# A hybrid block on eight cores: two runs of 32 rows per core in place of one run of 64

### What is the reference?

```python
u = rms_norm(h, g_pre); z = u @ w_in
y_a = rg_lru(causal_depthwise_conv(z[..., :D_RNN], conv_w, conv_b), ...)   # a scan along the tokens
y_b = forgetting_attention(q, k, v, log_f)     # causal, 8 heads of 128, decay from cumsum(log_f)
y_c = memory_attention(mq, mem_k, mem_v)       # 4 heads of 256 over 256 memory rows
merged = gates[0]*(y_a @ w_pa) + gates[1]*(y_b @ w_pb) + gates[2]*(y_c @ w_pc)
h = h + rms_norm(merged @ w_o, g_post)
h = h + rms_norm(square(relu(rms_norm(h, g_pre) @ w_up)) @ w_down, g_post)     # d_ff = 4096
```

### What was edited?

Each core now owns two runs of 32 tokens (RUN), 256 apart: core c has rows 32c to 32c+31 of either half of the sequence. Its window is aligned so that the early run ends at column 256 and the late one at 512. The early rows' scores are taken against the first 256 columns only (S_KEYS), and "mix" gives the early columns of the probabilities only the two key tiles that they meet. `fox_q` is ordered by run first, then head, then row. "pc" 0 and 1 move to between "wk" and "scores", the splits of `u` move ahead of the last scores and go into `uT` in place, feature-major.

Gains and biases come as tables of columns in two small DMAs on ScalarE's queue, and VectorE spreads them by transposes of 32x32 blocks whose input is repeated 32 times (`spread`): the first norm's gains at the start, the memory norm's gains and the gate biases after "split" 1, the three late gains in "branch" pa. The two matmuls and the copy of step "gain" go, and so do 13 DMAs of GpSimd. `own` is two copies, from tiles 3 and 1. TensorE gets 16 fills at the start and 4, 4 and 8 before turns 1 to 3.

```diff
-SLOTS += four("wmv") + four("wk") + four("pc") + four("wv") + four("pb") + four("wo")
+SLOTS += four("wmv") + four("wk")[:2] + four("pc")[:1] + four("wk")[2:] + four("pc")[1:] + four("wv") + four("pb") + four("wo")
-LATE_BUFFERS = {... 10: NUMBER["pc", 1] + 0.5, 11: NUMBER["pc", 1] + 0.5,
+LATE_BUFFERS = {... 10: NUMBER["pc", 2] + 0.5, 11: NUMBER["pc", 2] + 0.5,
+S_AT = (EARLY, EARLY + P, 0, P)
+S_KEYS = (T, T, EARLY, EARLY)
+S_AFTER_WK = (4, 8, 8, 8)
-FILL = {"post": 2, "first_sum": 9, "second_sum": 4, "turned": 4}
+FILL = {"start": 16, 1: 4, 2: 4, 3: 8, "post": 2, "first_sum": 9, "second_sum": 4, "turned": 4}
-STEPS = [("norm", 0), ("gain", 0), ("norm", 1), ("turn", 0), ("own", 0), ("norm", 2), ("turn", 1), ("high_low", 0), ("norm", 3)]
+STEPS = [("gain", 0), ("norm", 0), ("norm", 1), ("turn", 0), ("own", 0), ("norm", 2), ("turn", 1), ("own", 1), ("high_low", 0), ("norm", 3)]
...
-STEPS += [... ("wk", 0), ("nat_turn", "yc"), ("wk", 1), ("scores", 0), ("wk", 2), ("scores", 1)]
-STEPS += [("wk", 3), ("scores", 2), ("scores", 3)]
-STEPS += four("pc")[:2] + [("u_hl", j) for j in range(NT)]
-STEPS += [("prob_turn", b) for b in range(3)] + [("pc", 2), ("prob_turn", 3), ("pc", 3)]
+STEPS += [... ("wk", 0), ("nat_turn", "yc"), ("wk", 1), ("pc", 0), ("wk", 2), ("scores", 0)]
+STEPS += [("wk", 3), ("pc", 1), ("scores", 1), ("u_hl", 3), ("u_hl", 2), ("scores", 2), ("scores", 3), ("u_hl", 0)]
+STEPS += [("prob_turn", 0), ("prob_turn", 1), ("u_hl", 1), ("pc", 2), ("prob_turn", 2), ("prob_turn", 3), ("pc", 3)]
...
-X_TILE = (3, 0, 1, 2)
+X_TILE = (3, 1, 0, 2)
...
-                elif (name, i) == ("lru", 0):
-                    pool.wait_ge(xc_begun, 1)
-                    pool.dma_start(g_mem_all[:], gains["g_mem"].partition_broadcast(P)[:, 0]).then_inc(g_mem_landed, 16)
-                    for g in GATES:
-                        spread(gate[:, GATES.index(g)], b_gate_in[b:b + 1], bias_landed)
...
-                    pool.wait_ge(fs_done, 4)
-                    link(G.tensor_copy(u_hl[:, 0, i], u[:, i]))
+                    pool.wait_ge(fs_done, 2)
+                    link(G.tensor_copy(split_rows(0, i), natural(i)))
...
                     pool.dma_start(x_own[:], x_own_in).then_inc(late_landed, 16)
-                    for dst, row in ((g_post, "g_mix_post"), (g_pre2, "g_mlp_pre"), (g_post2, "g_mlp_post")):
-                        spread(dst, gains[row], late_landed)
...
-            for h in range(2):
-                act.dma_start(g_mix_row[...], gains["g_mix_pre"][:, h * HALF:(h + 1) * HALF]).then_inc(g_mix_landed, 16)
+            act.dma_start(g_mix_cols[:], g_mix_in).then_inc(g_mix_landed, 16)
             act.dma_start(params[:], params_in).then_inc(params_landed, 16)
+            act.dma_start(spread_cols[:], spread_in).then_inc(spread_landed, 16)
...
-                elif name == "gain":
-                    act.wait_ge(g_mix_spread, 1)
-                    A(g_mix_all[:], ps[:, GAIN_BANK:GAIN_BANK + 2]..., ACT.Copy).then_inc(g_mix_ready, 1)
...
+            def spread(dst, columns):
+                blocks = columns.shape[-1]
+                return V.transpose(dst.rearrange("p (b n) -> p b n", n=RUN), columns.unsqueeze(2).broadcast_to([P, blocks, RUN]))
...
                 if g == "pa":
+                    for n, dst in enumerate((g_post, g_pre2, g_post2)):
+                        spread(dst[:], late_cols[:, n]).then_inc(late_ready, 1)
+                    dve.wait_ge(late_ready, 3)
                     V.scalar_tensor_tensor(out=merged[:], ...).then_inc(merged_ready, 1)
...
+                elif name == "gain":
+                    dve.wait_ge(g_mix_landed, 16)
+                    spread(g_mix_all[:], g_mix_cols[:]).then_inc(g_mix_ready, 1)
+                elif name == "spread":
+                    dve.wait_ge(spread_landed, 16)
+                    spread(g_mem_all[:], g_mem_cols).then_inc(g_mem_ready, 1)
+                    for n in range(3):
+                        spread(gate[:, n], b_gate_cols[:, n]).then_inc(bias_ready, 1)
...
-                    V.tensor_copy(own[:], turned_bank(0)[:, :, P - OWN:P]).then_inc(own_ready, 1)
+                    c = RUN if i == 0 else 0
+                    V.tensor_copy(own[:, :, c:c + RUN], turned_bank(i)[:, :, P - RUN:P]).then_inc(own_ready, 1)
...
             pe.wait_ge(consts_ready, 3)
+            fill("start")
...
                 elif name == "turn":
+                    if i in FILL:
+                        fill(i)
                     turn(i)
...
-                    pe.wait_ge(fox_q_lo, 2 * i + 2)
-                    dst = ps[:, S_BANK[i]]
+                    pe.wait_ge(fox_q_lo, S_AFTER_WK[i])
+                    dst, keys, c = ps[:, S_BANK[i], 0:S_KEYS[i]], slice(0, S_KEYS[i]), slice(S_AT[i], S_AT[i] + P)
                     for k in range(KD):
-                        product(dst, lambda w: fox_q[:, w, k, i * P:(i + 1) * P], lambda w: uT[:, w, k], k == 0, False)
+                        product(dst, lambda w: fox_q[:, w, k, c], lambda w: uT[:, w, k, keys], k == 0, False)
...
-                    for j in range(NT):
-                        if i == 0:
-                            pe.wait_ge(*((u_hl_lo, j + 1) if j < NT - 1 else (u_hl_lo_pool, 1)))
-                        ins = product(ps[:, 4 + i % 4], lambda w: u_hl[:, w, j, i * P:(i + 1) * P], lambda w: fox_pT[:, w, j], j == 0, j == NT - 1)
+                    late, early, both = slice(EARLY, T), slice(0, EARLY), slice(0, T)
+                    for j, columns in ((2, late), (3, late), (0, late), (0, early), (1, both)):
+                        if i == 0 and j == 2:
+                            pe.wait_ge(ft_lo, 2)
+                            pe.wait_ge(u_hl_lo, 1)
+                        elif i == 0 and j == 3:
+                            pe.wait_ge(u_hl_lo_pool, 1)
+                        elif i == 0:
+                            pe.wait_ge(ft_lo, 4)
+                            pe.wait_ge(u_hl_lo, j + 2)
+                        ins = product(ps[:, 4 + i % 4, columns], lambda w: uT[:, w, i, j * P:(j + 1) * P], lambda w: fox_pT[:, w, j, columns], j == 2, j == 1)
```

More of the change, by code:

```diff
@@ L1029, in _ @@
                     half_gemm(number, rows_t[:, 2 * i:2 * i + 2], BANK[name], i == 0, i == 3)
-                elif name == "gain":
-                    pe.wait_ge(g_mix_landed, 32)
-                    for h in range(2):
-                        r = slice(h * OWN, h * OWN + 1)
-                        ins = mm(ps[:, GAIN_BANK + h], ones[r], g_mix_row[r], start=True, stop=True)
-                    ins.then_inc(g_mix_spread, 1)
                 elif name == "nat_turn":
@@ L1273 @@
                                                                    by_block(a["lru_lambda"][0])]
+    whole = lambda v: np.tile(v.reshape(D // RUN, RUN).T, (P // RUN, 1))
+    in_halves = lambda v: np.concatenate([np.tile(h.reshape(HALF // RUN, RUN).T, (OWN // RUN, 1)) for h in np.split(v, 2)])
     same = {
@@ L1298 @@
     r = run_bass_kernel_spmd(nc, in_maps, core_ids=list(range(NCORES)))
-    return np.concatenate([np.concatenate(np.split(r.results[core]["y"], 2), axis=1) for core in range(NCORES)])[None]
+    rows = [np.concatenate(np.split(r.results[core]["y"], 2), axis=1) for core in range(NCORES)]
+    return np.concatenate([y[half * RUN:(half + 1) * RUN] for half in range(2) for y in rows])[None]
```

143 lines of the change are left out of this document (79 added, 64 removed).

### What did one profiled run look like?

The page is one execution under the profiler, slowest core; times in us unless marked ns, Lnnn a source line. Parts: engine busy times, 40 slices in busy tenths (PEclk is TensorE's granted clock), DMA queues, the critical chain, the costliest instruction groups (busy, mean ns, idle before and its releaser), DMA issues.

```text
span 336.3 us, 5225 instructions; the slowest of 8 cores (331.9 to 336.3 us)
## 1 busy us (share of the span) xinstructions
PE 313.9 (93%) x1948; PEld 178.8 (53%) x1948; DVE 114.9 (34%) x202; ACT 104.9 (31%) x167; POOL 33.8 (10%) x52
## 2 busy tenths in 40 slices
PE   2599999999999999999899999999798999999993
PEld 0455664565446466666788846888236333333331
DVE  0852565764761746351533172211103000000001
ACT  4732438928555491321322061100023000000001
POOL 2023000203003047050000040000000000000000
PEclk9969999999999999999999999999979988888887
DMA  6999999999968699999999969929999999999950
GB/s 183 323 330 339 295 282 356 348 334 344 338 200 247 186 306 322 344 336 285 328 351 337 323 186 287 333 88 279 301 344 354 335 352 341 341 354 339 347 187 33
DMA packets 15404, 99.53 MB, mean 296 GB/s; under 512 B 1866, under 2 KB 1994, under 8 KB 4500
## 3 DMA queue, kind: packets, MB, share of 16 engines
q1 hardware_dynamic: 13680, 94.12, 85.1%
q0 software_dynamic: 832, 2.38, 2.7%
q10 hardware_dynamic: 868, 2.71, 2.4%
HBM read 98.94 MB, written 0.26 MB: 295 GB/s over the span
## 4 chain that ended last, share of the span: by engine, by line
PE 84%; DVE 7%; issue 4%; ACT 2%; DMA 1%; DVEq 0%; ACTq 0%
PE ps L947 36%; PE ps L937 11%; PE ps L938 10%; PE ps L939 10%; PE ps L954 4%; PE ps L1165 3%; PE ps L1015 2%; PE ps L1137 2%; PE ps L988 2%; PE ps L976 1%; DMA u<-x_win 1%; PE ps L1074 1%; DVE u L696 1%; DVE fox_pT L688 1%; ACT ps L527 1%
## 5 line engine op out<-in xcount | busy, mean ns | idle before, releaser
L947 PE MATMUL ps<-raw,own 128*64 128x512 f32 x160 | 38.8, 623 | 0.0
L947 PE MATMUL ps<-raw,hidden 128*64 128x512 f32 x128 | 34.4, 700 | 0.0
L947 PE MATMUL ps<-raw,u2T 128*64 128x512 f32 x128 | 33.5, 684 | 0.0
L776 DVE SCALAR_TENSOR_TENSOR xc<-ps,params,xc 128x511 f32<-128x511 f32 (+2 forms) x24 | 17.9, 748 | 30.6 <-ACT xc L590 28.9
L937 PE MATMUL ps<-uT,lru_hi 128*128 128x512 f32 x64 | 26.0, 406 | 0.0
L938 PE MATMUL ps<-uT,lru_hi 128*128 128x512 f32 x64 | 25.0, 390 | 0.0
L939 PE MATMUL ps<-uT,lru_lo 128*128 128x512 f32 x64 | 25.0, 390 | 0.0
L947 PEld LDWEIGHTS ps<-raw,own 128*64 128x64 f32 x160 | 10.6, 140 | 23.1 <-issue 23.1
L947 PEld LDWEIGHTS ps<-raw,hidden 128*64 128x64 f32 x128 | 10.3, 157 | 22.1 <-issue 22.1
L947 PEld LDWEIGHTS ps<-raw,u2T 128*64 128x64 f32 x128 | 10.0, 153 | 20.7 <-issue 20.5
L450 POOL TENSOR_TENSOR lru_x<-lru_x,lru_t 128x512 f32<-128x512 f32 x8 | 10.1, 1290 | 80.6 <-ACT lru_t L640 80.6
(11 more groups left out here) (210 smaller groups left out, 496.2 us busy)
## 6 DMA issues: line engine op xcount, KB each, us to landing
raw<-stream SPq DMA_DIRECT2D x84, 1024.0 KB, 19.3
lru_raw<-lru_w ACTq DMA_DIRECT2D x5, 512.0 KB, 9.8
u<-x_win SPq DMA_DIRECT2D x4, 512.0 KB, 7.3
lru_raw<-lru_w SPq DMA_DIRECT2D x3, 512.0 KB, 16.3
wri_raw<-w_ri SPq DMA_DIRECT2D x1, 1024.0 KB, 20.8
mem_in<-mem SPq DMA_DIRECT2D x2, 512.0 KB, 39.3
gate<-b_gate POOLq DMA_DIRECT2D x6, 128.0 KB, 17.0
g_mem_all<-g_mem POOLq DMA_DIRECT2D x1, 512.0 KB, 12.1
```

What stands on the lines that cost most here:

```text
L776: ins = V.scalar_tensor_tensor(out=xc[b % 2][:, s:T], in0=ps[:, 4 + b % 2, 0:T - s], scalar=cols[:, CW + CONV_W - 1 - s, b:b + 1], in1=xc[ ...
L947: ins = mm(ps[h * OWN:(h + 1) * OWN, bank], rows_k[:, kk], raw[BUFFER[n]][:, c:c + HALF], start=first and kk == 0, stop=last and kk == 1)
```

### How long did it take before?

| what | us |
|---|---|
| median of 3 runs (337.12 to 337.96) | 337.28 |
| the profiled execution, its own time | 337.88 |
| span of its slowest core (core 0) | 336.3 |
| spans of the eight cores | 331.9 to 336.3 |
| TensorE busy on core 0 | 313.9 |
| VectorE, ScalarE, GpSimd busy | 114.9, 104.9, 33.8 |
| bytes moved by DMA on core 0 | 99.53 MB |

### What was predicted before the run?

TensorE, busy 93% of the span, was taken as the bound, the weight stream second. Terms summed to -11.2 us from the profiled 337.88, giving 326.7, less 0.60 to the median: 326.1 us, range 322.5 to 330.5.

### Faster or slower?

The edit saved 2.6% of the run time.

The changed kernel takes **328.34 us** (median of 4 runs, 327.56 to 329.26) against 337.2 of the kernel before in the same session (4 runs, 336.75 to 337.96): ratio 0.974, 95% interval 0.970 to 0.977. The forecast was 326.1, in a range of 322.5 to 330.5. All ratios leave out executions in which one die ran at a clearly lower clock and ended later than the other, among them two of e8's seven and one of four each of e3 and e7, which took 357 to 367 us.

A forecast was written before the change was run, and what follows sets the result against it.

The forecast's parts named there:

- The forecast case: Whole kernel: narrow scores and mix save time, the weight stream still waits for mix; 326.1 us, chance 0.60.
- start: Up to "lru" 0: earlier first scaling and full clock in "q" start it near 20.9 instead of 22.56; -1.6 us.
- GpSimd's DMAs, relief of the stream: Thirteen DMAs dropped: worth 0 itself, but frees about 6 us of weight-stream time, needed for the stream to follow mix.
- late gains ahead of the merge: In "branch" pa, three spreads on VectorE delay the gate's sum and the copy "wmv" 0 needs; +1.4 us.
- pause in "wk": Idle 1.3 us in a run of 128 small matmuls shrinks because "pc" 0 breaks the run; -1.0 us.
- scores: Two of four blocks of 25 matmuls go from 512 to 256 columns, 0.227 to 0.120 us each; -5.3 us.
- mix, without waits: Eight mix steps fall from 2.72 to 2.12 us each with twelve narrow and three wide matmuls; -4.8 us.
- chain into mix: VectorE's softmax and low parts after scores 1 end later than TensorE's work; a 1.0 us wait, +0.35 us.
- it waits for mix then as now: Weight stream before the MLP: 14 us of room exceed the 11.2 gained, so its end moves with mix.
- About 4 us on the stream and no more: MLP end: TensorE can gain only about 4 us before weights limit it, unless the stream moves too.
- the first: Rival: in the MLP the clock falls to 0.81 at its old instant, 265.50; 2.6 us less, 323.5, chance 0.13.
- the split chain: Rival: strided splits on VectorE take half as long again and become the bound; 329.5 us, chance 0.16.

The follow-up runs named there:

- e8: Changed kernel with six fill matmuls in TensorE's waits for the merged sum behind "pb"; ratio 0.964 to the kernel before.
- e3: Changed kernel with mix back to twelve 512-column matmuls per step, late probabilities taken twice; 330.4 us, ratio 0.978 to the kernel before.
- e7: Changed kernel with score blocks 2 and 3 back to 512 columns, the 256 keys taken twice; ratio 0.986 to the kernel before.
- e5: Changed kernel with GpSimd's broadcasting DMAs back for all gains and biases but the first scaling's gain; 326.32 us, ratio 0.964 to the kernel before.
- e2: Changed kernel with the three late spreads moved on VectorE behind the merge of pa and the next gate's sum; ratio 0.970 to the kernel before.
- a_after: The changed kernel again, unedited, on another chip; 328.4 us, ratio 0.971 to the kernel before.
- e1: Changed kernel without the sixteen fills ahead of the first turn, those among turns 1 to 3 kept; 325.84 us, ratio 0.965 to the kernel before.
- e10: Changed kernel without all 32 fills ahead of and among the first turns; 328.93 us, ratio 0.973 to the kernel before.
- e11: Changed kernel with GpSimd's subtraction for the split of token tile 3 made in four instructions; ratio 0.969 to the kernel before.
- e9: Changed kernel with mix and "wv" run from last block to first, one weight buffer released after four steps of mix; median 327.49 us.

### Why was the prediction right, and where it was not?

The forecast case came: both stages narrowed at the forecast pace, and SP still waits for mix. By its steps:

| step | forecast | measured |
|---|---|---|
| start | -1.6 | -1.55 (mean of cores -1.1) |
| spread after "split" 1 | 0 | 0 ("lru" to the memory mix as before) |
| GpSimd's DMAs, relief of the stream | 0, but 6 us needed | 0, not needed (e5) |
| late gains ahead of the merge | +1.4 | +1.5 (1.5 less in e2 and e5) |
| pause in "wk" | -1.0 | -1.2 on these cores; in a_after nearly as long as before |
| scores | -5.3 | 6.0 for two blocks instead of 11.6: -5.6; e7 +4.4 net |
| second block's wait | +0.25 | 0.4 of wait |
| turns | -0.5 | -0.15 (1.91 for 2.05, with 0.2 of wait in it) |
| mix, without waits | -4.8 | -4.5 (17.41 for 21.92); e3 +4.1 net |
| chain into mix | +0.35 (a wait of 1.0) | +0.75 (1.43 of waits where 0.67 was) |

The measured terms add to -10.3, as the two profiled executions differ, where the forecast has -11.2.

- **Start**: the number held and half of its reason did not. The sixteen fills ahead of the turns, which the working let hold the first turn, do nothing; those among the turns do all of it (e1, e10). With no fills the earlier scaling alone gives nothing (e10 starts "lru" 0 where the kernel before does).
- **Late gains**: the queue behind the queue was as counted. e2 and e5 show that this part of the change costs 1.5 us on the way to mix, and e5 that the relief that was to pay for it is not used.
- **The pause in "wk"**: the number came, its reason did not. "pc" 0 breaks the run of small matmuls in every kernel here after the change, and in a_after the pause still has a mean of 1.1 us over the cores (1.3 before) and takes up to 2.0. That the first profile had a mean of 0.3 was luck; the last section has what it hangs on.
- **The chain into mix is the step that was mis-sized.** The softmax of block 1 was set at 2.8 from the earlier trace rows, where the scaling takes 0.49. The row of the last block, 1.69 under GpSimd's split, stood in the same trace; the change moves that split beside block 1, and the moved step's effect on the neighbour was not counted. Block 1 was thus 1.2 longer than counted; the waits came to 0.6 more than forecast. e11 gives 0.4 of this back.
- **Mix** is 0.3 off the 4.8 before its waits; the pace of 0.12 for a narrow matmul was right (197.53 to 197.65 to 197.77 in the new trace).
- **The stream**: "it waits for mix then as now" is right, on the evidence of 15.3 us at L420 and of e9. The arithmetic behind it, 8 us idle plus 6 of relief against 11.2, was wrong in that e5 waits as long without the relief: idle time was counted from 193.9 on alone, and the stream has more of it at 90 to 110 us. "About 4 us on the stream and no more" fits cores 2 and 3: at full clock they gain 3 to 6 us and then wait for weights.
- **From profile to median**: 326.7 was forecast for the profiled execution and 327.56 came, 0.9 off. The 0.60 taken off for the median of before had no ground: the new profiled execution lies 0.78 below its median. These two make 1.4 of the 2.2 us between 326.1 and 328.34.
- **Rivals**: the clock falls 5.7 us into the MLP on core 7, not at 265.5, so the first is out. (It is not tied to the MLP alone: in e2 it falls to 0.81 on cores 0 and 1 at 237, 11 us ahead of theirs.) Narrow splits kept their time (1.21 to 1.23 for 1024 columns), so the split chain, as it was put, is out too; a longer chain came by another cause. The full clock came at 7.5 to 10.4 us, under the fills. No narrow matmul is paced by its load.

### What carries over to other kernels?

A helper that is moved is not only late or early for its reader: look in the old trace what its neighbour's rows cost while it runs, and move that price with it. Undo each part of a change by itself before keeping it: a part with a good reason (here the relief of a stream with time to spare) can cost 1.5 to 2 us inside a change that gains 9. And where a weight stream waits for one stage to free its buffers, free one buffer earlier before shortening what follows.

### What did the runs show of the hardware that was not expected?

- The lower clock of 0.81 came to some cores of one die and not to others: in the first profile after, cores 0 and 1 have a mean clock of 0.958, cores 2 and 3 of the same die 0.990 and 0.997. The Trainium skill, page "TensorE: Matmul & The Clock Gate", section "Seeing it yourself", which the prediction drew on, ties it to a die; here the cores at 0.81 come in pairs (0 and 1, 4 and 5, 6 and 7), and in a_after none of the eight has it in the profiled execution of the same program, and one pair (4 and 5, or 6 and 7) in each of the three others.
- The pause in "wk" is not the work of any semaphore. On core 6 of a_after it is 1.82 us long; the timeline:

```profile
167.79 1.45 PE L997 MATMUL ps<-qT,raw 128*64 128x64 f32 x44
171.06 0.45 PE L997 MATMUL ps<-qT,raw 128*64 128x64 f32 x8 [1.82 <-issue]
```

and the DMA queues between 167 and 170 (packets, MB, share of 16 engines):

```profile
q1 hardware_dynamic: 129, 0.95, 94.7%
q8 instruction: 1, 0.02, 4.8%
```

One packet of the instruction queue lies there, and 4.8% of 16 engines' 3 us make it 2.3 us long, among the packets of the weights. The Trainium skill, page "Runtime: NRT & Kernel Launch", section "Instruction fetch mechanics", has instructions refilled in blocks of 16 KiB by a queue of the engine's own, which agrees with the 0.02 MB. The other traces tie the pause to such a packet. Over the cores of all profiles here TensorE pauses inside "wk" 74 times, 73 of them at one place of its order (ahead of the 57th matmul of "wk" 2; in the kernel before ahead of the 127th of "wk" 0 and 1), and each time it goes on 0.6 to 1.6 us after a packet of this queue has landed. In a_after the packet lands 1.1 to 2.3 us after "wk" 2 begins, and all eight cores pause; in e5 it lands within 0.5 us, and none does; in e1, which has 32 matmul records fewer ahead, none pauses there. So the pause is a wait for this fetch. Why the packet comes earlier in e5 stays open.
